# Moving the tile-1 searches of heads 0 and 1 to a later step, in a product-key expert kernel

**Profiler page.** How to read it: one execution, slowest core, us unless ns; L and a number is a source line. 1 busy time by engine, 2 the same in 40 slices (tenths; PEclk the granted TensorE clock), 3 DMA queues, 4 the chain that set the end, 5 groups by cost and what they waited for, 6 DMA issues and landing times.

```text
span 2543.6 us, 32835 instructions
## 1 busy us (share of the span) xinstructions
PE 2098.7 (83%) x11162; PEld 1495.9 (59%) x11162; DVE 1368.3 (54%) x2201; ACT 792.6 (31%) x1058; POOL 1388.6 (55%) x882
## 2 busy tenths in 40 slices
PE   5989999999899999984678878876777777777776
PEld 4889989998899999984334434422233322323222
DVE  6376676666542222248856746755445444444444
ACT  4556666666356554342011011011100100001000
POOL 2445555455689888756656565644444434333432
PEclk9999999999899999997889989999999999999999
DMA  8888888888656665637999999999999999999997
GB/s 239 205 222 208 224 209 220 223 214 223 183 177 186 186 186 183 218 125 297 359 395 377 387 409 368 390 421 376 422 421 422 422 421 421 422 422 422 422 422 292
DMA packets 295308, 784.77 MB, mean 309 GB/s; under 512 B 16484, under 2 KB 215860, under 8 KB 228660
## 3 DMA queue, kind: packets, MB, share of 16 engines
q0 software_dynamic: 86976, 585.14, 61.6%
q1 hardware_dynamic: 208260, 198.72, 25.2%
HBM read 733.47 MB, written 2.10 MB: 289 GB/s over the span
## 4 chain that ended last, share of the span: by engine, by line
DMA 44%; PE 16%; issue 14%; POOL 12%; DVE 8%; ACT 5%; POOLq 0%; SPq 0%; DVEq 0%; ACTq 0%
DMA mem_b<-in_peer_v,route 20%; POOL wlo L410 10%; DMA gain<-in_peer_u,route 9%; PE ps L741 8%; DMA wlo<-raw_all 7%; DMA raw_all<-in_w_in 6%; PE ps L499 2%; PE ps L501 2%; PE ps L500 2%; ACT whi L772 1%; ACT wlo L774 1%; POOL mem_b L433 1%; DMA mem_a<-in_peer_u,route 1%; DVE gain L1560 1%; DVE mem_a L1469 1%
## 5 line engine op out<-in xcount | busy, mean ns | idle before, releaser
L741 PE MATMUL ps<-mem_b,rinv 128*128 128x512 f32 x1920 | 916.3, 624 | 330.0 <-DMA mem_b<-in_peer_v,route 241.2
L741 PEld LDWEIGHTS ps<-mem_b,rinv 128*128 128x128 f32 x1920 | 361.2, 197 | 866.8 <-issue 474.5
L410 POOL TENSOR_TENSOR wlo<-raw_all,whi 128x1024 fp32r<-128x1024 f32 x264 | 705.4, 2678 | 165.6 <-ACT whi L772 164.9
L499 PE MATMUL ps<-h_split,whi 128*128 128x272 f32 (+1 forms) x2064 | 608.6, 295 | 43.2 <-DMA wlo<-raw_all 24.3
L501 PE MATMUL ps<-h_split,wlo 128*128 128x272 f32 (+1 forms) x2064 | 593.4, 288 | 0.0
L500 PE MATMUL ps<-h_split,whi 128*128 128x272 f32 (+1 forms) x2064 | 592.3, 287 | 0.0
L433 POOL DMA_INDIRECT mem_b<-in_peer_v,route x248 | 277.5, 1119 | 499.1 <-PE ps L741 435.8
L772 ACT ACTIVATE whi<-raw_all 128x1024 fp32r<-128x1024 f32 x356 | 374.6, 1057 | 486.9 <-PE ps L501 348.7
L1560 DVE CUSTOM_DVE_ANT_0 gain<-gain,rows 128x2048 f32<-128x2048 f32 x120 | 284.7, 2373 | 272.1 <-DMA gain<-in_peer_u,route 263.8
L499 PEld LDWEIGHTS ps<-h_split,whi 128*128 128x128 f32 x2064 | 394.3, 191 | 61.9 <-issue 27.1
L500 PEld LDWEIGHTS ps<-h_split,whi 128*128 128x128 f32 x2064 | 394.0, 191 | 5.1 <-issue 4.8
(11 more groups left out here) (253 smaller groups left out, 2030.4 us busy)
## 6 DMA issues: line engine op xcount, KB each, us to landing
raw_all<-in_w_in SPq DMA_DIRECT2D x196, 512.0 KB, 4.7
wlo<-raw_all POOLq DMA_DIRECT2D x92, 512.0 KB, 5.4
raw_all<-in_w_in SPq DMA_DIRECT2D x64, 256.0 KB, 4.7
raw_all<-in_ssd_out SPq DMA_DIRECT2D x32, 512.0 KB, 3.4
raw_all<-in_cf_out SPq DMA_DIRECT2D x32, 512.0 KB, 3.4
raw_all<-in_w_o SPq DMA_DIRECT2D x32, 512.0 KB, 3.5
raw_all<-in_peer_wq SPq DMA_DIRECT2D x32, 512.0 KB, 14.9
mem_b<-in_peer_v,route POOLq DMA_INDIRECT x248, 15.2
```

The costliest lines, as they stand in the source:

```text
L410: pool.tensor_tensor(wlo[q][:, :, :], raw[q][:, :, :], f32(whi[q][:, :, :]), ALU.subtract).then_inc(lo_ready[q], 1)
L499: pe.matmul(o, w_hi, hi, start=(k == 0), stop=False)
L741: last = pe.matmul(v_bank(tile_v, c), diag[b], vbuf[b][:, c * 512:(c + 1) * 512], start=False, stop=False, skip_group_check=True)
```

**Old kernel.**

- median of three runs: 2539.28 us (2533.16 to 2542.4)
- the profiled execution: time / span: 2545.54 us / 2543.6 us
- PE, DVE, ACT, POOL busy: 2098.7, 1368.3, 792.6, 1388.6 us
- mean granted TensorE clock: 0.964
- DMA moved: 784.77 MB, mean 309 GB/s
- chain that ended last: DMA 44%, PE 16%, issue 14%, POOL 12%, DVE 8%, ACT 5%

**Computes.**

```python
def peer(xf, peer_wq, peer_keys, peer_u, peer_v):
    T = xf.shape[0]                                       # 256
    q = (xf @ peer_wq).reshape(T, 8, 2, 128)
    s = jnp.einsum('thsk,shnk->thsn', q, peer_keys)       # 128 scores, two sides, 8 heads
    top_s, top_i = lax.top_k(s, 16)
    cand_s = top_s[:, :, 0, :, None] + top_s[:, :, 1, None, :]
    cand_i = top_i[:, :, 0, :, None] * 128 + top_i[:, :, 1, None, :]
    best_s, best_j = lax.top_k(cand_s.reshape(T, 8, 256), 16)
    idx = jnp.take_along_axis(cand_i.reshape(T, 8, 256), best_j, axis=-1)
    gate = jax.nn.softmax(best_s, axis=-1)
    ...
    ue = peer_u[idx]                                      # 16 rows of 2048 for each position and head
    act = gelu(jnp.einsum('td,thkd->thk', xt, ue)) * gate
    return jnp.einsum('thk,thkd->td', act, peer_v[idx])
```

**Patch.** The scores of heads 0 and 1 are copied out of PSUM by tile: tile 0 where they were, tile 1 into `late_scores`, 512 columns of `mem_a` that were unused in these steps. Before step 0 only tile 0 of head 0 is searched; tile 1 of head 0 was searched there too. Tile 1 of head 1 was searched at dot 2 of step 1. Both now are searched in step 7, at dots 3 and 6. The exponentials of tile 1's gates, taken head by head together with tile 0's before, are taken in one instruction in step 9. In step 0 the four low parts of the third query slab stand before gathers 10 to 13 in the GpSimd queue (before gathers 4 to 7 until now). The first four `peer_u` gathers of step 1 wait for 9 to 12 dots (for 13 to 16 until now). Counts of semaphores follow.

```diff
                 for k in range(TOPK):
                     b = k % UB
-                    if scores and 4 <= k < 4 + UNITS:
-                        low_parts(s + (S_WQ + 2), (k - 4,))
+                    low_at = 10 if isinstance(s, int) and s == 0 else 4
+                    if scores and low_at <= k < low_at + UNITS:
+                        low_parts(s + (S_WQ + 2), (k - low_at,))
...
                     elif tile_u is not None:
-                        pool.wait_ge(u_used, s * TOPK + (k - UB + 1))
+                        if isinstance(s, int) and s == 1 and k < UB:
+                            pool.wait_ge(u_used, TOPK - NF + k + 1)
+                        else:
+                            pool.wait_ge(u_used, s * TOPK + (k - UB + 1))
...
+            def sc_copy_by_tile(h):
+                act.wait_ge(sc_done, h + 3)
+                for t, dst in ((0, scs[h][:, 0:2, :]), (1, late_scores[:, 2 * h:2 * h + 2, :])):
+                    last = act.activation(dst, ps[:, 2 + h, 2 * t * NK:2 * (t + 1) * NK].rearrange(
+                        "p (a b) -> p a b", a=2), ACT.Copy)
+                last.then_inc(sc_copied, 1)
...
                     act.wait_ge(gexp_in, s)
-                    for t in range(NT):
-                        e = gates[:, ds(s + (t * PH - 1), 1), :].rearrange("p a b -> p (a b)")
-                        act.activation(e, e, ACT.Exp)
+                    e = gates[:, ds(s - 1, 1), :].rearrange("p a b -> p (a b)")
+                    act.activation(e, e, ACT.Exp)
+                if isinstance(s, int) and s == PH + 1:
+                    act.wait_ge(gexp_in, PH + 2)
+                    act.activation(gates[:, PH:2 * PH, :], gates[:, PH:2 * PH, :], ACT.Exp)
...
             find_experts(0, 0, [0])
+            dve.wait_ge(topk_done, 3)
             dve.tensor_copy(ixu[:, 0, :], idx[:, 0, :]).then_inc(ix_staged, 1)
-            find_experts(0, 0, [1])
...
                     if k == 4 and tile_v is None:
                         find_experts(1, 1, [0])
-                    if k == 2 and isinstance(s, int) and s == 1:
-                        find_experts(1, 1, [1])
+                    if isinstance(s, int) and s == PH - 1 and k in (3, 6):
+                        find_experts(k // 3 - 1, k // 3 - 1, [1])
```

More of the change, by code:

```diff
@@ L173, in build @@
         keyrow = mem_a[:, 5632:7680].rearrange("p (a b) -> p a b", a=2 * PH)
+        late_scores = mem_a[:, 7680:8192].rearrange("p (a b) -> p a b", a=4)
         gates = route[:, 0:256].rearrange("p (a b) -> p a b", b=TOPK)
@@ L963, in _ @@
             high_parts(S_WQ + 1, (3,))
-            sc_copy(0, 0)
+            sc_copy_by_tile(0)
             q_copy(1, 1)
-            sc_copy(1, 1)
+            sc_copy_by_tile(1)
             def step(s, par, tile_u, tile_v, scores, finds):
@@ L1395, in find_experts @@
                 n = len(tiles)
[L1396 to L1399, removed]
+                base = (h + (PH if tiles[0] else 0)) * TOPK_STEPS
                 local = [0]
@@ L1408, in hold, with sc @@
                     settle(dve)
-                sc = scs[j]
+                if tiles[0]:
+                    def sc(q):
+                        return late_scores[:, 2 * h + q - 2, :]
+                else:
+                    def sc(q):
+                        return scs[j][:, q, :]
                 dve.wait_ge(sc_copied, h + 3)
@@ L1413, in find_experts @@
                 for q in qq:
-                    last = dve.max(topv[:, q, 0:8], sc[:, q, :])
+                    last = dve.max(topv[:, q, 0:8], sc(q))
                 done(last)
@@ L1417, in find_experts @@
                 for q in qq:
-                    dve.max_index(topi[:, q, 0:8], topv[:, q, 0:8], sc[:, q, :])
-                    last = dve.match_replace(left[:, q, :], topv[:, q, 0:8], sc[:, q, :], LOW)
+                    dve.max_index(topi[:, q, 0:8], topv[:, q, 0:8], sc(q))
+                    last = dve.match_replace(left[:, q, :], topv[:, q, 0:8], sc(q), LOW)
                 done(last)
@@ L1457, in find_experts @@
                                              bestv[:, t, :], bestv[:, t, 0:1], None, ALU.subtract)
-                if tiles[-1] == NT - 1:
-                    last.then_inc(gexp_in, 1)
+                last.then_inc(gexp_in, 1)
                 dve.tensor_scalar(part[:, 0, tt, :], bestj[:, tt, :], 4, None, ALU.logical_shift_right)
@@ L1483, in find_experts @@
                         pick[:, 0, t, :], float(NK), pick[:, 1, t, :], ALU.mult, ALU.add)
[L1484 to L1489, removed]
+                last.then_inc(topk_done, 1)
+                assert local[0] == TOPK_STEPS, local[0]
             dve.memset(idx[:, NT * PH:, :], 0)
             find_experts(0, 0, [0])
+            dve.wait_ge(topk_done, 3)
             dve.tensor_copy(ixu[:, 0, :], idx[:, 0, :]).then_inc(ix_staged, 1)
-            find_experts(0, 0, [1])
             def weights(s, par):
@@ L1542, in step @@
                     if k == (UB if tile_v is None else 9) and tile_u is not None:
-                        if finds and tile_v is not None:
+                        if finds:
                             dve.wait_ge(topk_done, s + 4)
+                        if isinstance(s, int) and s == PH - 1:
+                            dve.wait_ge(topk_done, PH + 4)
                         if not (isinstance(s, int) and s < 2):
```

**Outcome.** Change in run time: -0.29%.

| | before | after |
|---|---|---|
| median of 20 runs | 2542.39 us | 2536.48 us |
| ratio after / before, 95% interval | | 0.9971 [0.9959, 0.9983] |
| span of the profiled execution | 2543.6 us | 2528.4 us |
| first gather of step 0 | 1158.12 us | 1157.98 us |
| busy PE, DVE, POOL | 2098.7, 1368.3, 1388.6 us | 2101.6, 1371.3, 1397.1 us |

What follows compares the result with a forecast made beforehand. Expert steps from step 1 on were taken as bound by gathers, with DMA engines partly idle where the change acts. The sum 10.9 - 1 - 2 gave about 8 us off, 2531 us, range 2523 to 2540.

Steps and rivals of the forecast that it cites:

- the gain in step 0: Steps 0 and 1: searching tile 1 of head 0 before the first dot leaves DMA engines idle 10.9 us; moving it recovers time.
- Nearly all of the 10.9 us back: Three 10 us windows where DMA engines idle 0.27, 0.20 and 0.62: nearly all of that 10.9 us is expected back.
- step 0 ends some 10 us earlier: Step 0: dots can follow the landings from about 1165 us on, so the step should end some 10 us earlier.
- the search before the first dot: Before step 0, VectorE searches tile 1 of head 0 from 1157.79 to about 1174.5 us; first dot begins at 1175.89 us.
- one term for the moved searches and the earlier gathers together: Steps 0 and 1: dots start earlier and step 1's first gathers skip needless waits; together nearly all of 10.9 us.
- in the late low parts only a cost: Step 0: the third slab's low parts come later and may delay the first weights; 1 us taken against the gain.
- the search that left step 1: Step 1, tile-1 search: no gain, since gathers covered most of it and head 2's search will find fewer gathers landed.
- The 1 us for the Gelu on ScalarE: Step 0: later low parts let the fourth slab, its high parts and Gelu hold up the first weights; 1 us cost.
- The 2 us for the two searches in step 7: Step 7: two half searches with three dots between them cost 2 us, between 0 and 8.
- the four buffers ahead cover most of each half: Step 7: reason for the 2 us cost; four buffers ahead cover most of each half search.
- The way to the other side: Step 7: each half costs as much as step 6's whole search, 16.2 us together, time about 2545 us; chance of slower 0.05.

**Why the prediction came out right, and which of its steps did not.**

The prediction took 8 us off the time; 7.4 us were measured (0.9971 times, interval 0.9959 to 0.9983, which is 4.3 to 10.4 us). Its 2531 us count from the median of three runs, 2539.3 us; 20 runs gave 2542.4 us before and 2536.5 us after. The main cause is that the DMA engines, which bound the expert steps, idle less in steps 0 and 1: from 30 to 130 us behind the first gather 13.4 us were idle before (13.5 and 13.3 in two traces), and 5.4 and 5.7 us with the change. The weights of step 2 come 7.5 us earlier (159.2 to 151.6 us behind the first gather, each a mean of two traces), as much as the 7.9 us of idle time that went. About half of it comes from the searches moved out of the way and about half from first gathers of step 1 that go out earlier. The moved searches cost 2.5 us of that at the end. The traces thus account for 5.0 us, inside the measured interval.

- The prediction looked for the gain in step 0, and the place was right: step 0 was bound by VectorE with the DMA engines partly idle, and later steps by gathers. The five steps behind it, the same in all kernels, take the same time with and without it, apart from the spread of one execution (442.8 to 445.2 us in seven of eight traces; 451.8 us in the eighth, of the kernel before, and 444.0 us when that kernel was traced again).
- "Nearly all of the 10.9 us back" (the idle time of three windows at the end of step 0) was too much, and the step that failed is the one before it, that step 0 ends some 10 us earlier. The first dot did begin 12.5 us earlier. But 2.7 us of it went to waiting for the second to fourth gather, 3.1 us to the search of head 1, which took 14.4 us instead of 11.3 us beside two low parts of GpSimd, and 2.1 us to one dot beside another. Step 0 ended 4.5 us earlier, and 4.1 us of the 10.9 us of DMA idle time stayed. The four low parts held VectorE up for about 7 us beside the search before, and for 5 us beside another search and a dot after: they were moved, not removed. The prediction took the search before the first dot for VectorE's own work that ended at about 1174.5 us. It ended at 1175.9 us, and with the queue of GpSimd changed and this search left in place it took 11.1 us instead of 18.1 us.
- The prediction had one term for the moved searches and the earlier gathers together, sized by the idle time, with no size for either, and saw in the late low parts only a cost. With the searches moved alone, the weights of step 2 came at 155.6 us, with only the two changes to GpSimd's queue (late low parts, earlier gathers of step 1) at 154.6 us, with all at 151.6 us, and in the kernel before at 159.2 us. By these numbers the searches bring 3.0 to 3.6 us. Letting the first `peer_u` gathers of step 1 wait only for the dots that free their buffers brings 3.0 us (with the searches moved) to 3.9 us (without). The low parts behind ten gathers bring 0.7 to 0.9 us. Each variant has one trace, and two executions of the kernel before differ by 1.5 us here: the two larger parts stand clear of that, the third does not.
- Nothing was expected from the search that left step 1, and that was borne out: with the searches moved alone step 1 took 93.0 us, against 92.4 and 90.8 us before. That gathers already issued covered it is the reading; no run moves that search alone.
- The 1 us for the Gelu on ScalarE, which was to wait for the high parts of the fourth slab once the low parts of the third came later, was not needed. In the changed kernel ScalarE had those high parts at 1209.9 us and later waited 5.5 us for the last dots before the Gelu.
- The 2 us for the two searches in step 7 were about right. They take 10.9 us each, and cost 3.5 us over steps 7 and 8 and 2.5 us at the end; without them, steps 7 and 8 took 159.2 us instead of 162.7 us. One search of both tiles takes 17.4 us in step 6, and that step is 8.1 us longer than the one behind it: the cost is not in proportion to VectorE's time. The DMA engines were busy without a gap through the first of the two searches and idle for 1.5 us behind the second, against 5.2 us behind the long one. That fits the prediction's reason, that the four buffers ahead cover most of each half.
- The way to the other side, that each half costs as much as the whole search of step 6, 16.2 us together, did not come, by the same 3.5 us.

That 8 us lies so near the measured 7.4 us is in part luck. By the traces the term of 10.9 us came to 7.5 us, the 1 us was not there and the 2 us came to 2.5 us, which is 5.0 us. Inside the 7.5 us the searches, from which the prediction argued, bring a third of its 10.9 us, and the earlier gathers as much again. No trace shows where the 2.4 us between 5.0 and 7.4 us would come from; they are less than the interval leaves open.

**What to carry to other kernels.**

When a kernel is bound by gathers into a ring, ask of each gather which consumer really frees its buffer: where the ring changes its length between two steps, the old count waits for too much. Here that was worth 3.0 to 3.9 us, as much as taking two searches, one of them 18 us long, out of steps 0 and 1 (3.0 to 3.6 us). Work on VectorE costs less in pieces with a few dots between them: here two pieces of 10.9 us cost 3.5 us where one of 17.4 us, in another step, cost 8. Moving an instruction of GpSimd out of the way of one VectorE instruction only helps if it does not land beside the next one: with the low parts moved and nothing else, one search became 7 us shorter, and the next search and a dot together 4.7 us longer.

**What the runs showed of the hardware that was not expected.**

In these traces VectorE instructions with two inputs in SBUF and GpSimd's subtraction, the low part, wait for each other to the end. A `tensor_tensor` of 0.42 us took 3.13 us in the search before step 0 of the kernel before, and ended at 1169.12 us, just behind a low part that ended at 1168.83 us:

```profile
1165.99 3.13 DVE L1469 TENSOR_TENSOR mem_a<-mem_a,iota 128x256 f32<-128x256 f32 x1
1166.45 2.38 POOL L410 TENSOR_TENSOR wlo<-raw_all,whi 128x1024 fp32r<-128x1024 f32 x1
```

It goes the other way too: in the changed kernel the low part of 1194.73 us, which began in the middle of a dot, took 3.56 us instead of 2.35 us. The Trainium skill, page "SBUF — State Buffer", section "Who interferes with whom", says that a VectorE instruction with two SBUF inputs contends with a GpSimd instruction that reads SBUF, and calls the ports that the two share an exclusive lock. The trace agrees that one waits for the end of the other, with the 3.13 us; which of the two was issued first it doesn't show, as the record of the `tensor_tensor` begins 0.46 us ahead of the low part's and a gather was being issued until then. The `max` of the same search, with one input, kept its 0.42 to 0.49 us.

The dots also slow the issue of gathers, with no low part near. Issuing a gather took 0.95 us beside a search and 1.91 us in the middle of dots that follow each other without a pause (2.21 us for the first behind a wait), and each then followed the other at the pace of the dots, 2.21 us apart. That is still under the 2.5 us that 1 MB took where the DMA engines were full (32 gathers in the 79.5 us of step 7 of the kernel before). A small `tensor_tensor` did not do the same: in the kernel before, one of 0.41 us at 1160.88 us lay within the issue of a gather that took 0.95 us, as long as its neighbours.
